# Gate-weighted one-hots made by ScalarE instead of VectorE, and the scalings of the delta rule over four jobs, in a two-block model kernel

## The chip, the cores and the metric

The kernel runs on one core of a Trainium2 chip. The metric is the device time of one execution in microseconds (us).

## The reference

The reference is a forward pass over 512 tokens of width 1024: a block with chunked attention, a state-space mixer, memory attention and a product-key expert layer, then two hybrid layers, each with a state-space (SSD) mixer, latent attention, a gated delta rule and a feed-forward part. Two parts matter here. In the expert layer each token has, for 8 heads, the 16 best pairs of keys (a, b), each with a gate; expert 128 a + b is a row of two tables of 16384 rows:

```
e = jnp.take_along_axis(cidx, pos, axis=-1)
g = jax.nn.softmax(top, axis=-1)
act = jax.nn.gelu(jnp.einsum('thkd,td->thk', u_tab[e], xb), approximate=False)
w = (g * act).astype(xb.dtype)
return jnp.einsum('thk,thkd->td', w, v_tab[e])
```

In the delta rule each of 8 heads solves a triangular system per chunk, with v and k scaled by per-token factors as right-hand sides:

```
kb = k * beta[..., None]
a_mat = jnp.where(strict, jnp.einsum('bhcld,bhcmd->bhclm', kb, k) * decay, 0.0)
rhs = jnp.concatenate([v * beta[..., None], kb * jnp.exp(g)[..., None]], axis=-1)
sol = lax.linalg.triangular_solve(a_mat + jnp.eye(L, dtype=jnp.float32), rhs,
                                  left_side=True, lower=True)
```

## The kernel before

Every stage is written as one program per engine; the order on an engine is that of the code, and engines wait for each other on semaphores. Large products are done in three passes over numbers split into a high and a low part (`product`, L102 to L106): ScalarE makes the high part of a weight tile (L541), VectorE or GpSimd the low part (L553, L562).

**Experts** (`choose_and_dot`). The first 128 tokens gather the rows of their experts; VectorE multiplies those rows with the tokens (`row_dot`, L2018). For the other 384 tokens all 128 tiles of the table are multiplied with the tokens (a "dot": 8 chunks of 3 matmuls of 384 columns), and the result goes through Gelu on ScalarE (`after_dot`, L1889, preceded by the cast of the high part of the tile two dots on). What gate a token gives each of the 16384 experts is made by TensorE, token by token, as the product of two one-hot matrices (L1851): `hotB` marks the second key of each of the token's 128 pairs, `hotA` marks the first key and carries the gate. Tokens go in groups of 4; `HOTS = 2` groups have buffers. There are three blocks of 128 such tokens, so 3 x 32 groups. In each block VectorE first chooses (top 16 and indices) while TensorE does 13 or 14 dots; then TensorE transposes keys and gates, ScalarE copies them out (L1907: `first`, `second`, `gateT`), TensorE does one more dot, and then the gate stretch begins: a group's four gate products, five chunks of dots, the next group, and so on. Beside it VectorE makes both one-hots of a group, then one `row_dot`, and where a dot is due the low part of a weight tile; ScalarE copies each group's result out (`fill`, L1894) and does `after_dot` when a dot is complete, five times in eight groups.

**Delta rule** (`delta_rule`), run for two halves of four heads in each of two layers, so four times. The triangular inverse is built by 24 jobs (6 levels, 4 heads). Job j on TensorE is `w(j + 1)`, `v(j)` (L3031), `turn_back(j - 1)`; ScalarE copies the result of `w` (L3159, `Wb`), which `v` waits for; VectorE does three operations (L3245, L3215, L3250). From job 4 on, each four jobs also carry one head's other work: eight transposes of its v and k (`turn`, L3043), v scaled by ScalarE (`vb`, L3166, four 128x128 tiles), k decayed by VectorE (`kd`, L3257), k scaled by ScalarE (`kb`, L3173, four tiles, shown as writing hT; it waits for `kd`, which reads the same transposed k), and q scaled by VectorE (`qg`, L3259).

Of the kernel before, what the change touches and what calls it, by code (L numbers as in the profile page):

```python
# [11 lines left out]
ALU = mybir.AluOpType  # L12
# [1697 lines left out]
def choose_and_dot(nc, dram, weights, xnH, xnL, iota, room, qT, keys, hT, scratch, banks, ident, spare, rstd, pairs, A, act_pair):  # L1710
# [7 lines left out]
    with ExitStack() as held:  # L1718
        def sb(name, shape, dt=F32):
            return held.enter_context(nc.sbuf_tensor(name, shape, dt))  # L1720
        first, second, gateT = spare[:, 0, :], spare[:, 1, :], rstd
        hotA, hotB = sb("first_hot", [P, HOTS, TOKENS, PK]), sb("second_hot", [P, HOTS, TOKENS, PK])
        s1 = nc.alloc_sbuf_tensor_at("pair_scores", [P, 2 * PH, PK], F32, offset=SCORES_AT)
        sv = sb("key_top", [P, 2 * PH, TOP])
        si = sb("key_index", [P, 2 * PH, TOP], U32)
# [47 lines left out]
        first_high, first_low = (part[:, 0, :] for part in act_pair)  # L1773
        names = [f"act{u}_stored" for u in range(4)] + ["early_loaded", "early_weighed", "early_high"]
        with stage(nc, "spilled scored kept dve_step logits exps gates_ready turned laid hot used tokens_done block_filled "
                       "activated block_stored x_turned x_laid rows_ready rows_used pairs_activated " + " ".join(names)) as (
                block, spilled, scored, kept, dve_step, logits, exps, gates_ready, turned, laid, hot, used, tokens_done, filled,
                activated, block_stored, x_turned, x_laid, rows_ready, rows_used, pairs_activated, *act_stored, early_loaded, early_weighed, early_high):

            @block.sync  # L1780
            def _(sp):
# [37 lines left out]
            def _(pe):  # L1819
# [25 lines left out]

                def gates(m):
                    pe.wait_ge(hot, m + 1)
                    if m >= 4:
                        pe.wait_ge(filled, m - 3)
                    for k in range(TOKENS):  # L1850
                        last = nc.tensor.matmul(banks[2 + m % 4][:, k * P:(k + 1) * P], hotB[:, m % HOTS, k, :], hotA[:, m % HOTS, k, :],  # L1851
                                                start=True, stop=True)
                    last.then_inc(tokens_done, 1)
# [17 lines left out]
            def _(act):  # L1871
# [12 lines left out]
                def after_dot(n):  # L1884
# [3 lines left out]
                        act.wait_ge(act_stored[n % 4], 16 * (n // 4))  # L1888
                    nc.scalar.activation(A[:, n % 4, :], banks[n % 2][:, 0:DENSE], ACT.Gelu).then_inc(activated, 1)  # L1889

                def fill(t, g):
                    m = place[t, g]
                    act.wait_ge(tokens_done, m + 1)
                    nc.scalar.copy(G[:, :, TOKENS * g:TOKENS * g + TOKENS],  # L1894
                                   banks[2 + m % 4].rearrange("p (t i) -> p i t", i=PK)).then_inc(filled, 1)
# [3 lines left out]
                for t in range(TT):  # L1899
                    for k in range(EARLY_DOTS[t]):  # L1900
                        after_dot(first_dot[t] + k)
                        if k == 9:
                            act.wait_ge(logits, t + 1)
                            nc.scalar.activation(tab[:, 2, :], tab[:, 2, :], ACT.Exp).then_inc(exps, 1)
                    act.wait_ge(turned, t + 1)
                    for k, dst in enumerate((first, second, gateT)):
                        nc.scalar.copy(dst[:, t * P:(t + 1) * P], banks[6][:, k * P:(k + 1) * P]).then_inc(laid, 1)  # L1907
                    after_dot(first_dot[t] + EARLY_DOTS[t])
                    if t in blocks[1:]:
                        act.wait_ge(block_stored, 16 * PARTS * blocks.index(t))  # L1910
                    done = 0
                    for g in groups_of(t):
                        fill(t, g)
                        while (done + 1) * DC <= (g + 1 - groups_of(t)[0]) * chunks_beside(t):
                            after_dot(gate_dot[t] + done)
                            done += 1
# [30 lines left out]
            def _(dve):  # L1947
# [73 lines left out]
                for t in range(TT):  # L2021
                    choose(t)
                    dve.wait_ge(laid, 3 * t + 3)
                    lows = [i for i in on_vector if gate_dot[t] < i - 1 < first_dot[t + 1]]
                    for g in groups_of(t):
                        m = place[t, g]
                        if m >= HOTS:
                            dve.wait_ge(tokens_done, m - HOTS + 1)
                        n = t * P + g * TOKENS
                        for k in range(TOKENS):  # L2030
                            v.tensor_scalar(hotA[:, m % HOTS, k, :], iota, first[:, n + k:n + k + 1], gateT[:, n + k:n + k + 1],
                                            ALU.is_equal, ALU.mult)
                        v.tensor_tensor(hotB[:, m % HOTS], iota.unsqueeze(1).to_broadcast([P, TOKENS, PK]), bc(second[:, n:n + TOKENS], PK),
                                        ALU.is_equal).then_inc(hot, 1)
                        row_dot(row_behind[m])
                        while lows and (lows[0] - 1 - gate_dot[t]) * DC <= (g - groups_of(t)[0]) * chunks_beside(t):
                            weights.split_low(dve, v, DC, base + lows.pop(0))
                    for i in lows:
                        weights.split_low(dve, v, DC, base + i)
# [865 lines left out]
def delta_rule(nc, dram, psum, layer, yT, vT, small, cum, row_parts, pick, smallN, cumN, col, cst, ones, ring, weights, rstd, banks, ident, scratch, tools,  # L2905
# [3 lines left out]
    with ExitStack() as held:  # L2909
# [56 lines left out]
        for hb in range(2):  # L2966
# [6 lines left out]
            first_bank = (2, 3, 0, 6)  # L2973
            with stage(nc, "rows_spread products_done masked exps ends_done dve_step banks_used ends_exp odd_turned packed halves_loaded "
                           "pool_step firsts_by_pool first_by_dve kbs_ready level_ready w_done w_copied v_done updated t_turned t_copied "
                           "kv_turned v_scaled k_decayed k_scaled n_turned n_made m_made odd_made solved u_copied wt_copied "
                           "state_ready ws_done v_new_ready o_done ds_done o_copied decayed") as (
                    block, spread, products, masked, exps, ends, dve_step, used, ends_exp, odd_turned, packed, halves_loaded,
                    pool_step, firsts_by_pool, first_by_dve, kbs_ready, level_ready, w_done, w_copied, v_done, updated, t_turned, t_copied,
                    turned, v_scaled, k_decayed, k_scaled, n_turned, n_made, m_made, odd_made, solved, u_copied, wt_copied,  # L2980
                    state_ready, ws_done, v_new, o_done, ds_done, o_copied, decayed):

                @block.sync
# [8 lines left out]
                def _(pe):  # L2992
# [38 lines left out]
                            last = nc.tensor.matmul(banks[4 + j % 2][:, p * P:(p + 1) * P], second_half(x)[:, p, :], Wb[j % 2][:, p, :], start=True, stop=True)  # L3031
                        last.then_inc(v_done, 1)

                    def turn(x):
                        if x:
                            pe.wait_ge(v_scaled, x)
                            pe.wait_ge(k_scaled, x)
                        else:
                            pe.wait_ge(t_copied, B4)
                        for n, src in enumerate((vT[:, heads[x]], xp[:, 4 + heads[x] // 2])):  # L3040
                            for t in range(TT):
                                s = slice(t * P, (t + 1) * P)
                                last = nc.tensor.transpose(banks[6 + n][:, s], src[:, s], ident)  # L3043
                        last.then_inc(turned, 1)

                    def turn_back(j):
                        pe.wait_ge(updated, j + 1)
# [25 lines left out]
                    for j in range(total):  # L3073
                        if j == 0:
                            turn_first(B4 - 1)
                        if j + 1 < total:
                            w(j + 1)
                        if j >= 4 and j % 4 == 0 and j // 4 <= B4:
                            turn(j // 4 - 1)
                        v(j)  # L3080
                        if j >= 1:
                            turn_back(j - 1)
# [58 lines left out]
                def _(act):  # L3141
# [13 lines left out]
                    for j in range(total):  # L3155
# [5 lines left out]
                        if 0 <= x < B4:  # L3161
                            h = heads[x]
                            if step == 0:
                                act.wait_ge(turned, x + 1)
                                for t in range(TT):
                                    last = nc.scalar.activation(vb[:, x, t, :], tiles4(banks[6])[:, t, :], ACT.Copy,  # L3166
                                                                scale=smallN[:, t, BETA_ROWS + h:BETA_ROWS + h + 1])
                                last.then_inc(v_scaled, 1)
                            if step == 1:
                                act.wait_ge(k_decayed, x + 1)  # L3170
                                act.wait_ge(kbs_ready, 1)
                                for t in range(TT):
                                    last = nc.scalar.activation(kb[:, x, t, :], tiles4(banks[7])[:, t, :], ACT.Copy, scale=kbs[:, t, x:x + 1])  # L3173
                                last.then_inc(k_scaled, 1)

                    for x in range(B4):
                        act.wait_ge(solved, x + 1)
# [8 lines left out]
                def _(dve):  # L3186
# [56 lines left out]
                    for j, (k, x) in enumerate(jobs):  # L3243
# [8 lines left out]
                            v.tensor_tensor(final(x, 1), inverse(x), half_mask(LEVELS), ALU.mult).then_inc(odd_made, 1)  # L3252
                        y, step = divmod(j - 5, 4)
                        if 0 <= y < B4:
                            if step == 0:
                                dve.wait_ge(turned, y + 1)
                                v.tensor_tensor(kd[:, y], tiles4(banks[7]), bc(g_end[:, y, :], P), ALU.mult).then_inc(k_decayed, 1)  # L3257
                            if step == 2:
                                v.scalar_tensor_tensor(qg[:, y, :], xp[:, heads[y] // 2, 0:T], GDN_SCALE, eg[:, y].rearrange("p t n -> p (t n)"),  # L3259
                                                       ALU.mult, ALU.mult)  # L3260
                    turned_half(total - 1)
# [237 lines left out]
```

## Time and profile before

| | |
|---|---|
| median of 3 runs (lowest, highest) | 4693.05 us (4687.57, 4697.0) |
| profiled execution | 4697.76 us, of which its span is 4695.7 us |
| TensorE busy | 4484.2 us (95%) |
| VectorE busy | 3126.7 us (67%) |
| ScalarE busy | 1712.0 us (36%) |
| GpSimd busy | 970.1 us (21%) |
| mean granted TensorE clock | 0.984 of full speed |

The shares are means over many stages. The gate stretches run from about 872 to 984 us, 1047 to 1159 us and 1223 to 1334 us of the span; the four solves of the delta rule begin at about 2083, 2171, 3456 and 3544 us.

### The profile page before, as it was taken

What the parts mean: (1) busy time and instruction counts of PE and PEld (TensorE: products, weight loads), DVE (VectorE), ACT (ScalarE), POOL (GpSimd) and SP (SyncE); (2) the same over time, 40 slices, a digit from 0 to 9 for tenths busy, and PEclk for the clock granted to TensorE, in tenths of its full rate; (3) what the DMA queues carried; (4) which work ended last, traced back from release to release, by engine and by line L of the source; (5) the groups of instructions that cost most, each with busy time, mean ns of one, the idle gap of its engine ahead of it and who ended that gap; (6) DMA issues with size and microseconds to landing.
All of it is one profiled execution on the core that took longest, in us unless ns stands there. A gap on an engine that the chain in (4) does not pass through costs nothing. (4 is left out here: it accounts for less than half of the span.)

```text
span 4695.7 us, 60725 instructions
## 1 busy us (share of the span) xinstructions
PE 4484.2 (95%) x23048; PEld 3821.8 (81%) x23048; DVE 3126.7 (67%) x5382; ACT 1712.0 (36%) x2853; POOL 970.1 (21%) x934
## 2 busy tenths in 40 slices
PE   9889899999999999988999999999988999999999
PEld 7428689999999999877777778888877777878887
DVE  6576757899978888876555665533776655665443
ACT  4414433334333333433333343422423424353332
POOL 4661005664633333022000011000022010020000
PEclk9999999999999999989999999999999999999999
DMA  3002125798989999410222213233201221313332
GB/s 117 27 36 93 52 90 164 254 304 278 308 294 354 335 340 338 141 35 19 86 70 66 77 50 114 93 96 98 90 5 46 86 80 41 94 46 111 100 95 81
DMA packets 236465, 610.74 MB, mean 130 GB/s; under 512 B 23312, under 2 KB 108560, under 8 KB 235024
## 3 DMA queue, kind: packets, MB, share of 16 engines
q1 hardware_dynamic: 199312, 472.62, 31.4%
q0 software_dynamic: 36864, 134.23, 7.9%
q8 instruction: 185, 3.03, 0.3%
q14 instruction: 104, 0.85, 0.1%
HBM read 557.22 MB, written 49.55 MB: 129 GB/s over the span
## 5 line engine op out<-in xcount | busy, mean ns | idle before, releaser
L553 DVE TENSOR_TENSOR weight_low<-ring,weight_high 128x1024 fp32r<-128x1024 f32 (+2 forms) x648 | 759.9, 1173 | 940.3 <-PE banks L106 888.5
L541 ACT CAST weight_high<-ring 128x1024 fp32r<-128x1024 f32 (+2 forms) x728 | 730.0, 1004 | 541.8 <-PE banks L106 530.7
L104 PE MATMUL banks<-x_high,weight_high 128*128 128x512 f32 x1856 | 758.0, 408 | 30.1 <-DVE weight_low L553 17.0
L106 PE MATMUL banks<-x_high,weight_low 128*128 128x512 f32 x1856 | 726.5, 391 | 0.0
L105 PE MATMUL banks<-x_low,weight_high 128*128 128x512 f32 x1856 | 726.4, 391 | 0.0
L104 PEld LDWEIGHTS banks<-x_high,weight_high 128*128 128x128 f32 x1856 | 350.7, 189 | 122.5 <-issue 26.8
L553 POOL TENSOR_TENSOR weight_low<-ring,weight_high 128x1024 fp32r<-128x1024 f32 (+1 forms) x22 | 50.4, 2295 | 1927.6 <-PE banks L106 1844.9
L105 PEld LDWEIGHTS banks<-x_low,weight_high 128*128 128x128 f32 x1856 | 351.0, 189 | 82.1 <-issue 10.6
L106 PEld LDWEIGHTS banks<-x_high,weight_low 128*128 128x128 f32 x1856 | 350.4, 189 | 74.7
L104 PE MATMUL banks<-xn_high,weight_high 128*128 128x384 f32 x1024 | 353.6, 345 | 16.4 <-POOL weight_low L562 15.7
L105 PE MATMUL banks<-xn_low,weight_high 128*128 128x384 f32 x1024 | 343.1, 335 | 0.0
L106 PE MATMUL banks<-xn_high,weight_low 128*128 128x384 f32 x1024 | 343.1, 335 | 0.0
L104 PE MATMUL banks<-act_high,weight_high 128*128 128x384 f32 x688 | 233.1, 339 | 2.3 <-PEq L61 2.3
L106 PE MATMUL banks<-act_high,weight_low 128*128 128x384 f32 x688 | 232.4, 338 | 0.0
L105 PE MATMUL banks<-act_low,weight_high 128*128 128x384 f32 x688 | 232.4, 338 | 0.0
L1700 POOL DMA_INDIRECT rows_v<-in_peer_v,pair_rows x128 | 152.2, 1189 | 369.1 <-DVE pair_sum L2204 327.4
L1700 POOL DMA_INDIRECT scratch<-in_peer_u_rows,pair_rows x128 | 172.1, 1344 | 225.4 <-DVE pair_weight L2018 214.3
L104 PEld LDWEIGHTS banks<-xn_high,weight_high 128*128 128x128 f32 x1024 | 193.1, 189 | 22.4 <-POOL weight_low L562 21.5
L562 POOL TENSOR_TENSOR weight_low<-ring,weight_high 128x256 fp32r<-128x256 f32 x232 | 193.1, 865 | 59.0 <-PE banks L106 58.7
L104 PE MATMUL banks<-up_high,weight_high 128*128 128x512 f32 x512 | 199.2, 389 | 0.0
L105 PE MATMUL banks<-up_low,weight_high 128*128 128x512 f32 x512 | 199.2, 389 | 0.0
L106 PE MATMUL banks<-up_high,weight_low 128*128 128x512 f32 x512 | 199.2, 389 | 0.0
(679 smaller groups left out, 9707.3 us busy)
## 6 DMA issues: line engine op xcount, KB each, us to landing
ring<-in_peer_u SPq DMA_DIRECT2D x128, 512.0 KB, 4.6
ring<-in_peer_v SPq DMA_DIRECT2D x128, 512.0 KB, 5.5
ring<-in_w_up SPq DMA_DIRECT2D x64, 512.0 KB, 3.6
ring<-in_w_down SPq DMA_DIRECT2D x64, 512.0 KB, 3.5
ring<-in_w_gate SPq DMA_DIRECT2D x48, 512.0 KB, 3.6
acts<-dot_act SPq DMA_DIRECT2D x124, 192.0 KB, 4.0
activations<-acts SPq DMA_DIRECT2D x124, 192.0 KB, 5.6
ring<-in_w_gdn_in SPq DMA_DIRECT2D x34, 512.0 KB, 3.6
```

What stands on the lines that cost most here:

```text
L104: nc.tensor.matmul(out, w_high, x_high, start=start, stop=False)
L105: nc.tensor.matmul(out, w_high, x_low, start=False, stop=False)
L106: return nc.tensor.matmul(out, w_low, x_high, start=False, stop=stop)
L541: self.nc.scalar.copy(self.wH[:, g % HIGHS, 0:kc * P], self.ring[:, g % SLOTS, 0:kc * P]).then_inc(self.high_made, 1)
L553: ops.tensor_tensor(self.wL[:, g % LOWS, 0:kc * P], self.ring[:, g % SLOTS, 0:kc * P], self.wH[:, g % HIGHS, 0:kc * P].bitcast(F32), ALU.s ...
L562: last = ops.tensor_tensor(self.wL[:, g % LOWS, w], self.ring[:, g % SLOTS, w], self.wH[:, g % HIGHS, w].bitcast(F32), ALU.subtract)
L1700: self.nc.gpsimd.indirect_dma_start(out, None, table, where).then_inc(self.loaded[row_home(k, turn)], 16)
```

## The change

In the gate stretches VectorE no longer makes `hotA`. ScalarE makes it in two passes: first the distance |i - key| of each position from the token's key (Abs, with the negated key as bias), then relu(gate - gate x distance), which is the gate at distance 0 and 0 elsewhere (Relu, with the negated gate as scale and the gate as bias). Keys and gates are negated once per block (two operations). The first two groups of a block are built right after the copies of L1907; group g + 2 is built behind `fill` of group g. In the delta rule the eight transposes are dealt out four and four over two jobs, and the scalings of v and k two tiles at a time over four jobs; `kd` and `qg` each stand one job later.

```diff
+                def build(t, g):
+                    m, n = place[t, g], g * TOKENS
+                    for k in range(TOKENS):
+                        last = nc.scalar.activation(hotA[:, m % HOTS, k, :], iota, ACT.Abs, bias=offsets[:, n + k:n + k + 1])
+                    last.then_inc(distances, 1)
+                    act.wait_ge(distances, m + 1)
+                    for k in range(TOKENS):
+                        last = nc.scalar.activation(hotA[:, m % HOTS, k, :], hotA[:, m % HOTS, k, :], ACT.Relu, scale=negated[:, n + k:n + k + 1],
+                                                    bias=gateT[:, t * P + n + k:t * P + n + k + 1])
+                    last.then_inc(first_ready, 1)
...
+                        nc.scalar.mul(offsets, banks[6][:, 0:P], -1.0).then_inc(laid_aside, 1)
+                        nc.scalar.mul(negated, banks[6][:, 2 * P:3 * P], -1.0).then_inc(laid_aside, 1)
...
                         fill(t, g)
+                        if g + HOTS in groups_of(t):
+                            build(t, g + HOTS)
...
-                        for k in range(TOKENS):
-                            v.tensor_scalar(hotA[:, m % HOTS, k, :], iota, first[:, n + k:n + k + 1], gateT[:, n + k:n + k + 1],
-                                            ALU.is_equal, ALU.mult)
...
-                        if j >= 4 and j % 4 == 0 and j // 4 <= B4:
-                            turn(j // 4 - 1)
+                        x, step = divmod(j - 4, 4)
+                        if 0 <= x < B4 and step == 0:
+                            turn_v(x)
+                        if 0 <= x < B4 and step == 1:
+                            turn_k(x)
...
-                                act.wait_ge(turned, x + 1)
-                                for t in range(TT):
+                                act.wait_ge(v_turned, x + 1)
+                            if step == 2:
+                                act.wait_ge(k_decayed, x + 1)
+                                act.wait_ge(kbs_ready, 1)
+                            for t in (2 * (step % 2), 2 * (step % 2) + 1):
+                                if step < 2:
                                     last = nc.scalar.activation(vb[:, x, t, :], tiles4(banks[6])[:, t, :], ACT.Copy,
...
-                            if step == 0:
-                                dve.wait_ge(turned, y + 1)
+                            if step == 1:
+                                dve.wait_ge(k_turned, y + 1)
...
-                            if step == 2:
+                            if step == 3:
                                 v.scalar_tensor_tensor(qg[:, y, :], xp[:, heads[y] // 2, 0:T], GDN_SCALE, eg[:, y].rearrange("p t n -> p (t n)"),
```

The first place is ScalarE's row where a gate stretch begins. Before, the copies of the transposed keys and gates (spare, rstd) are followed at once by the cast of a weight tile, and then come fills (gate_block) and dots:

```order
L1907 COPY spare<-banks 128x128 x2
L1907 COPY rstd<-banks 128x128
L541 CAST weight_high<-ring 128x1024
L1889 ACTIVATE dot_act<-banks 128x384
L1894 COPY gate_block<-banks 128x128x4 x2
L541 CAST weight_high<-ring 128x1024
```

In the change the same place reads as follows (L1896 is the Abs, L1900 the Relu; lines are those of the changed kernel):

```order
L1920 COPY spare<-banks 128x128 x2
L1920 COPY rstd<-banks 128x128
L1922 ACTIVATE spare<-banks 128x128
L1923 ACTIVATE spare<-banks 128x128
L1896 ACTIVATE first_hot<-iota,spare 128x128 x4
L1900 ACTIVATE first_hot<-first_hot,rstd,spare 128x128 x4
L1896 ACTIVATE first_hot<-iota,spare 128x128 x4
L1900 ACTIVATE first_hot<-first_hot,rstd,spare 128x128 x4
L541 CAST weight_high<-ring 128x1024
L1891 ACTIVATE dot_act<-banks 128x384
L1907 COPY gate_block<-banks 128x128x4
L1896 ACTIVATE first_hot<-iota,spare 128x128 x4
```

Two negations and sixteen activations have come ahead of the cast, and eight activations follow each fill.

The second place is ScalarE's row in the loop of jobs of the delta rule, at its first heads (the copies into ring are `Wb`, those into hT are `kb`). Before:

```order
L3159 COPY ring<-banks 128x256 x6
L3166 ACTIVATE gdn_vb<-banks,smallN 128x128 x4
L3159 COPY ring<-banks 128x256
L3173 ACTIVATE hT<-banks,gdn_kbs 128x128 x4
L3159 COPY ring<-banks 128x256 x3
L3166 ACTIVATE gdn_vb<-banks,smallN 128x128 x4
```

In the change:

```order
L3187 COPY ring<-banks 128x256 x6
L3198 ACTIVATE gdn_vb<-banks,smallN 128x128 x2
L3187 COPY ring<-banks 128x256
L3198 ACTIVATE gdn_vb<-banks,smallN 128x128 x2
L3187 COPY ring<-banks 128x256
L3201 ACTIVATE hT<-banks,gdn_kbs 128x128 x2
L3187 COPY ring<-banks 128x256
L3201 ACTIVATE hT<-banks,gdn_kbs 128x128 x2
```

There are now two scalings between neighbouring copies where there were four and, twice in a head, none; the first scaling of k stands one copy later.

The third place is TensorE's row in the same loop (L3031 is `v`, L3051 `turn_back`, L3018 `w`). Before, all eight transposes stand ahead of one `v`:

```order
L3018 MATMUL banks<-scratch,ring 128x128 x2
L3043 MATMUL banks<-ident,gdn_v 128x128 x4
L3043 MATMUL banks<-ident,gdn_qk 128x128 x4
L3031 MATMUL banks<-ring,gdn_Tt 128x128 x2
L3051 MATMUL banks<-ident,scratch 128x128 x2
L3018 MATMUL banks<-scratch,ring 128x128 x2
```

In the change (`v` is L3050, `turn_back` L3076, `w` L3037):

```order
L3037 MATMUL banks<-scratch,ring 128x128 x2
L3060 MATMUL banks<-ident,gdn_v 128x128 x4
L3050 MATMUL banks<-ring,gdn_Tt 128x128 x2
L3076 MATMUL banks<-ident,scratch 128x128 x2
L3037 MATMUL banks<-scratch,ring 128x128 x2
L3068 MATMUL banks<-ident,gdn_qk 128x128 x4
```

The transposes of k have moved behind one `v`, ahead of the next.

## Rows read from the trace of the kernel before

**Rows 1.** Busy time by stretch: us, then busy (instructions) of PE, PEld, DVE, ACT, POOL.

```profile
1060.00:1100.00 40.00, 40.00 (x264) 40.00 (x263) 40.00 (x88) 17.86 (x28) 15.99 (x12) 1.00 0.84 281
1100.00:1140.00 40.00, 40.00 (x266) 40.00 (x266) 40.00 (x87) 16.41 (x26) 16.17 (x12) 1.00 0.86 283
```

**Rows 2.** Timeline of PE, second gate stretch: start, duration; groups 0, 1, 3, 4, 31.

```profile
1047.37 1.05 PE L1851 MATMUL banks<-first_hot,second_hot 128*128 128x128 f32 x8
...
1051.48 1.16 PE L1851 MATMUL banks<-first_hot,second_hot 128*128 128x128 f32 x8 [0.45 <-DVE second_hot L2033]
...
1058.60 1.05 PE L1851 MATMUL banks<-first_hot,second_hot 128*128 128x128 f32 x8
...
1062.10 1.05 PE L1851 MATMUL banks<-first_hot,second_hot 128*128 128x128 f32 x8
...
1156.42 1.05 PE L1851 MATMUL banks<-first_hot,second_hot 128*128 128x128 f32 x8
```

**Rows 3.** Who TensorE waited for from 740 to 1400: total us, times, longest.

```profile
PE banks L104 <- POOL weight_low L562: 15.7, 14, 2.6
...
PE banks L1851 <- DVE second_hot L2033: 1.8, 4, 0.7
```

**Rows 4.** Timeline of ACT in the same stretch, from the copies of keys and gates.

```profile
1043.74 0.30 ACT L1907 COPY rstd<-banks 128x128 f32<-128x128 f32 x1
1043.90 1.08 ACT L541 CAST weight_high<-ring 128x1024 fp32r<-128x1024 f32 x1
...
1059.69 0.59 ACT L1894 COPY gate_block<-banks 128x512 f32<-128x512 f32 x1 [2.90 <-PE banks L1851]
1060.18 1.06 ACT L541 CAST weight_high<-ring 128x1024 fp32r<-128x1024 f32 x1
1061.13 0.50 ACT L1889 ACTIVATE dot_act<-banks 128x384 f32<-128x384 f32 x1
```

**Rows 5.** Groups of ACT by shape, whole span: count, busy us, mean ns, idle before.

```profile
L1123 ACT ACTIVATE mla_probs<-scratch,spare 128x128 f32<-128x128 f32 x16 | 6.4, 402 | 8.9 <-DVE spare L1090 8.6
L609 ACT ACTIVATE mem_high<-qkT,vec 128x256 fp32r<-128x256 f32 x8 | 3.3, 496 | 1.0 <-PEq L61 1.0
L423 ACT ACTIVATE uT<-qkT 128x256 f32<-128x256 f32 x8 | 2.9, 407 | 0.0
L1907 ACT COPY spare<-banks 128x128 f32<-128x128 f32 x8 | 1.7, 272 | 0.0
L1904 ACT ACTIVATE to_turn<-to_turn 128x128 f32<-128x128 f32 x4 | 1.2, 311 | 0.0
L3166 ACT ACTIVATE gdn_vb<-banks,smallN 128x128 f32<-128x128 f32 x64 | 18.3, 368 | 10.6 <-PE banks L3043 10.6
L3173 ACT ACTIVATE hT<-banks,gdn_kbs 128x128 f32<-128x128 f32 x64 | 18.3, 368 | 33.8 <-DVE gdn_kd L3257 33.8
```

**Rows 6.** Groups of DVE from 868 to 1335 us, same columns.

```profile
L2031 DVE TENSOR_SCALAR first_hot<-iota,spare,rstd 128x128 f32<-128x128 f32 x384 | 122.8, 391 | 26.0 <-ACT rstd L1907 26.0
```

**Rows 7.** Timeline of one solve of the delta rule, the first two heads.

```profile
2087.05 0.60 PE L3043 MATMUL banks<-ident,gdn_v 128*128 128x128 f32 x4
...
2087.48 0.60 PE L3043 MATMUL banks<-ident,gdn_qk 128*128 128x128 f32 x4
2087.92 0.61 PE L3031 MATMUL banks<-ring,gdn_Tt 128*128 128x128 f32 x4
...
2090.68 0.68 DVE L3257 TENSOR_TENSOR gdn_kd<-banks,gdn_end 128x512 f32<-128x512 f32 x1
...
2091.40 1.14 ACT L3173 ACTIVATE hT<-banks,gdn_kbs 128x128 f32<-128x128 f32 x4 [1.80 <-DVE gdn_kd L3257]
...
2092.42 0.66 ACT L3159 COPY ring<-banks 128x256 f32<-128x256 f32 x2
2092.86 0.71 PE L3031 MATMUL banks<-ring,gdn_Tt 128*128 128x128 f32 x4 [1.44 <-ACT ring L3159]
...
2094.61 1.22 DVE L3259 SCALAR_TENSOR_TENSOR gdn_qg<-gdn_qk,hT 128x512 f32<-128x512 f32 x1
```

**Rows 8.** Who TensorE waited for over the whole span.

```profile
PE banks L3031 <- ACT ring L3159: 27.0, 16, 1.9
```

More of the change, by code:

```diff
@@ L1722, in choose_and_dot @@
         hotA, hotB = sb("first_hot", [P, HOTS, TOKENS, PK]), sb("second_hot", [P, HOTS, TOKENS, PK])
+        offsets, negated = first[:, 0:P], second[:, 0:P]
         s1 = nc.alloc_sbuf_tensor_at("pair_scores", [P, 2 * PH, PK], F32, offset=SCORES_AT)
@@ L1775, in choose_and_dot @@
         with stage(nc, "spilled scored kept dve_step logits exps gates_ready turned laid hot used tokens_done block_filled "
-                       "activated block_stored x_turned x_laid rows_ready rows_used pairs_activated " + " ".join(names)) as (
+                       "activated distances_made first_hot_ready laid_aside block_stored x_turned x_laid rows_ready rows_used pairs_activated " + " ".join(names)) as (
                 block, spilled, scored, kept, dve_step, logits, exps, gates_ready, turned, laid, hot, used, tokens_done, filled,
-                activated, block_stored, x_turned, x_laid, rows_ready, rows_used, pairs_activated, *act_stored, early_loaded, early_weighed, early_high):
+                activated, distances, first_ready, laid_aside, block_stored, x_turned, x_laid, rows_ready, rows_used, pairs_activated, *act_stored, early_loaded, early_weighed, early_high):
             @block.sync
@@ L1847, in gates @@
                     pe.wait_ge(hot, m + 1)
+                    pe.wait_ge(first_ready, m + 1)
                     if m >= 4:
@@ L1907, in _ @@
                         nc.scalar.copy(dst[:, t * P:(t + 1) * P], banks[6][:, k * P:(k + 1) * P]).then_inc(laid, 1)
+                    if groups_of(t):
+                        nc.scalar.mul(offsets, banks[6][:, 0:P], -1.0).then_inc(laid_aside, 1)
+                        nc.scalar.mul(negated, banks[6][:, 2 * P:3 * P], -1.0).then_inc(laid_aside, 1)
+                        act.wait_ge(laid_aside, 2 * blocks.index(t) + 2)
+                        act.wait_ge(laid, 3 * t + 3)
+                        for g in groups_of(t)[:HOTS]:
+                            build(t, g)
                     after_dot(first_dot[t] + EARLY_DOTS[t])
@@ L2975, in delta_rule @@
                            "pool_step firsts_by_pool first_by_dve kbs_ready level_ready w_done w_copied v_done updated t_turned t_copied "
-                           "kv_turned v_scaled k_decayed k_scaled n_turned n_made m_made odd_made solved u_copied wt_copied "
+                           "v_turned k_turned v_scaled k_decayed k_scaled n_turned n_made m_made odd_made solved u_copied wt_copied "
                            "state_ready ws_done v_new_ready o_done ds_done o_copied decayed") as (
@@ L2979, in delta_rule @@
                     pool_step, firsts_by_pool, first_by_dve, kbs_ready, level_ready, w_done, w_copied, v_done, updated, t_turned, t_copied,
-                    turned, v_scaled, k_decayed, k_scaled, n_turned, n_made, m_made, odd_made, solved, u_copied, wt_copied,
+                    v_turned, k_turned, v_scaled, k_decayed, k_scaled, n_turned, n_made, m_made, odd_made, solved, u_copied, wt_copied,
                     state_ready, ws_done, v_new, o_done, ds_done, o_copied, decayed):
@@ L3032, in v, with turn_v, turn_k @@
                         last.then_inc(v_done, 1)
-                    def turn(x):
+                    def turn_v(x):
                         if x:
-                            pe.wait_ge(v_scaled, x)
-                            pe.wait_ge(k_scaled, x)
+                            pe.wait_ge(v_scaled, 2 * x)
                         else:
                             pe.wait_ge(t_copied, B4)
-                        for n, src in enumerate((vT[:, heads[x]], xp[:, 4 + heads[x] // 2])):
-                            for t in range(TT):
-                                s = slice(t * P, (t + 1) * P)
-                                last = nc.tensor.transpose(banks[6 + n][:, s], src[:, s], ident)
-                        last.then_inc(turned, 1)
+                        for t in range(TT):
+                            s = slice(t * P, (t + 1) * P)
+                            last = nc.tensor.transpose(banks[6][:, s], vT[:, heads[x], s], ident)
+                        last.then_inc(v_turned, 1)
+                    def turn_k(x):
+                        if x:
+                            pe.wait_ge(k_scaled, 2 * x)
+                        for t in range(TT):
+                            s = slice(t * P, (t + 1) * P)
+                            last = nc.tensor.transpose(banks[7][:, s], xp[:, 4 + heads[x] // 2, s], ident)
+                        last.then_inc(k_turned, 1)
                     def turn_back(j):
@@ L3163, in _ @@
                             if step == 0:
-                                act.wait_ge(turned, x + 1)
-                                for t in range(TT):
+                                act.wait_ge(v_turned, x + 1)
[4 more added lines that the diff above has]
+                                if step < 2:
                                     last = nc.scalar.activation(vb[:, x, t, :], tiles4(banks[6])[:, t, :], ACT.Copy,
                                                                 scale=smallN[:, t, BETA_ROWS + h:BETA_ROWS + h + 1])
[L3168 to L3172, printed above, removed]
+                                else:
                                     last = nc.scalar.activation(kb[:, x, t, :], tiles4(banks[7])[:, t, :], ACT.Copy, scale=kbs[:, t, x:x + 1])
-                                last.then_inc(k_scaled, 1)
+                            last.then_inc(v_scaled if step < 2 else k_scaled, 1)
                     for x in range(B4):
```

## The prediction

> **What bounds the kernel now.** I read the busy time by stretch first, then TensorE's timeline and its waits, then the rows of the engine that gets the new work. In a gate stretch TensorE and VectorE are both busy for 40.00 of 40 us, ScalarE for 16.4 to 17.9 [rows 1]. Two full engines leave open which one sets the pace. The timeline tells: the gate products of groups 3 and 4 begin at 1058.60 and 1062.10, 3.50 us apart, and no idle time stands before them; only group 1 waits, 0.45 us, for VectorE's one-hots [rows 2]. Over all the dots and gates from 740 to 1400 us TensorE waits 1.8 us for one-hots and 15.7 us for GpSimd's low parts, which the change doesn't touch [rows 3]. So TensorE sets the pace of 3.5 us a group, and VectorE keeps up with it without slack. From the first gate products of a block to the last it is 1156.42 - 1047.37 = 109.05 us for 31 steps. In the delta rule it is otherwise: there TensorE waits 27.0 us for ScalarE's copies `Wb` in 16 waits, one for each head of the four solves [rows 8].
>
> **What leaves VectorE.** 384 operations with 122.8 us of busy time [rows 6], 1.28 us a group. I cost this at nothing gained but the few waits in 109.05 us: TensorE stays busy without a gap, so an earlier one-hot only makes VectorE wait for a free buffer. Its `row_dot` and low parts then have 1.28 us of room in each 3.5.
>
> **What ScalarE gets.** Per group four Abs with one pointer operand (a bias per partition), then four Relu with two (scale and bias), both 128x128 and SBUF to SBUF. What does such an instruction hold the engine for? The same shape from SBUF takes 402 ns with one pointer operand (L1123) and 311 ns with none (L1904); at 256 columns it is 496 against 407 (L609, L423), and out of PSUM 368 against 272 (L3166, L1907) [rows 5]. A pointer operand thus costs 0.09 us in all three pairs. Instructions behind each other overlap: the fill of 0.59 us is followed by the cast 0.49 us after its start, the cast of 1.06 by Gelu after 0.95 [rows 4], and four scalings of 0.368 take 1.14 us [rows 7], (1.14 - 0.368) / 3 = 0.257 from start to start. That is 0.10 to 0.11 of overlap, so an Abs holds the engine for 0.402 - 0.10 = 0.30 us.
>
> The trace has no activation with two pointers. The bounds are: the second is free (Relu 0.30), or it costs what the first does (0.39). I take 0.39, since the 0.09 was the same whether scale or bias was the pointer (L3166 and L609 a scale, L1123 a bias), which looks like a price per operand read. A lower bound for both kinds is the scaling out of PSUM, 0.257, though its source is another memory.
>
> The Relus wait for the last Abs to have written: the overlap of 0.10 is lost, and a release costs about 0.04 (`kd` ends at 2090.68 + 0.68 = 2091.36, `kb` begins at 2091.40 [rows 7]). A build is then 4 x 0.30 + 0.14 + 4 x 0.39 = 2.90 us.
>
> The Trainium skill, "ScalarE: Activation LUTs", section "What ACT_TABLE_LOAD costs", states 186 ns + 0.833 ns a column, about 93 ns more for each pointer operand, and an overlap of about 93 ns. The trace agrees for one pointer (0.09 us); no row has two. By the page a build would be 4 x 0.293 + 0.14 + 4 x 0.386 = 2.86 us, and the sum below 4 us smaller. The same page's "Rules for kernel authors" says to use VectorE rather than ScalarE for relu and its like, which speaks against this change; here VectorE's operation does compare and gate in one pass of 0.39 us, and ScalarE needs two.
>
> **ScalarE as the bound.** Beside builds ScalarE has a fill per group, 0.49 us, and five times in eight groups cast and Gelu, 0.95 + (0.50 - 0.11) = 1.34 [rows 4]. Per group: 0.49 + 2.90 + 5/8 x 1.34 = 4.23 us, against TensorE's 3.50. ScalarE becomes the bound. From the end of build 0 to the end of build 31 there lie 31 builds (89.9 us), 30 fills (14.7) and 19 dots (one ahead of the first fill, 18 behind groups 1 to 28; 25.5): 130.1 us. Nothing in it waits for TensorE: a fill needs the products of a group whose one-hots were ready two builds ago. The start is hidden: the copies end at 1043.90 [rows 4], two negations (0.272 - 0.10 = 0.17 each [rows 5]) and a drain of 0.14 bring 1044.38, build 0 then ends at 1047.28, and TensorE comes to the products at 1047.37, having one dot to do meanwhile. That cover has 0.1 us left; what build 0 takes longer would be lost three times. What is late next: the cast of a weight tile stands behind a build, VectorE's low part behind the cast, and TensorE's dot behind that, but both follow ScalarE's pace and cost no more than it. So a block loses 130.1 - 109.05 = 21.0 us, and **three blocks 63 us**. If the second pointer is free, a build is 2.54 and a block loses 9.9; at 0.257 for all eight it is 2.20 and nothing is lost (108.4 us).
>
> **Delta rule.** Before, `kd` follows three operations of its job, `kb` waits for `kd`, four scalings follow, and only then the copy that `v` needs: `kd` 2090.68, `kb` 2091.40, copy 2092.42, `v` 2092.86, which had waited 1.44 us [rows 7]. In the change all of this stands one job later, so `kd`'s wait stays. Two things shorten the wait: two scalings stand ahead of the copy and not four, 2 x 0.257 = 0.51 us less; and the `v` that is late is now the one behind the next head's four transposes, which fill 2087.92 - 2087.48 = 0.44 us of the wait. The number of transposes, scalings, `kd` and `qg` is the same. Each of 16 waits (mean 27.0 / 16 = 1.69 us) becomes 0.95 us shorter: **15 us less**. The bounds are nothing, if VectorE (whose `qg` takes 1.22 us and now stands in the job of that late `v`) is as late as ScalarE was, and 27.0 us, all of the waiting [rows 8]. The last head's `turn_k` and `kb` still end three jobs before the loop does.
>
> **Sum.** 63 - 15 = +48 us. The profiled execution took 4697.76 us, 4.7 over the median of 4693.05; on the median I predict 4741 us. About 0.2% (9 us) is what a measurement of this kernel can tell from no change.
>
> **The rivals.**
> - *ScalarE keeps up* (faster). If an activation with pointers holds the engine for only 0.257 us, as out of PSUM, ScalarE needs 3.5 us a group and TensorE keeps its pace; what is left is the delta rule, 4693 - 15 = 4678 us. It decides at a build of 2.2 us. Against it: the SBUF rows, 402 against 368 ns, and the wait between the two passes. Chance 0.1.
> - *The second pointer is free.* 3 x 9.9 - 15 = +15, so 4708 us. For it: no row has two pointers. Against it: the same 0.09 for either operand. Chance 0.13.
> - *The delta rule gains nothing*: VectorE's `kd` and `qg` in neighbouring jobs take the place of the copies. +63, so 4756 us. For it: `qg` of 1.22 us exceeds a job's slack; against it: of 16 waits all are for the copy [rows 8]. Chance 0.1.
> - *VectorE set the pace of the gates*, being full [rows 1], and TensorE speeds up. TensorE has no gap to close [rows 2], so it could win no more than the 1.8 us of waits [rows 3]; I give it no chance of its own.
>
> My forecast has 0.67. The range is 4702 to 4768 us: below lies the free second pointer with a few us more won in the delta rule; above, the delta rule without gain and a drain of 0.3 in place of 0.14 us (0.16 x 31 x 3 = 15, less what is gained). Faster by over 0.2%: 0.09; within 0.2%: 0.07 (part of the free pointer); slower by over 0.2%: 0.84.
>
> **What the profile will show.** If right: in the gate stretches ScalarE is busy throughout, the gate products start 4.2 us apart on average in place of 3.5, and TensorE's waits ahead of them name ScalarE's Relu; Abs takes 0.40 and Relu 0.49 us; VectorE shows gaps of about a third; the last products of a block come 130 us after the first. In the solves TensorE's waits for `Wb` fall from 27 to about 12 us, and the sixteen `kb` waits for `kd` remain. Wrong would be a pace of 3.5 us (ScalarE's price), a Relu as long as an Abs (the pointer), or waits for `Wb` of the old size (the chain).

## The result, and the profile after

| | before | changed |
|---|---|---|
| median | 4695.02 us (4 runs, 4687.57 to 4700.41) | 4743.01 us (4 runs, 4736.96 to 4744.57) |
| profiled execution, its span | 4697.76, 4695.7 us | 4736.96, 4735.2 us |
| ratio, 95% interval | | 1.0092 (1.0072 to 1.0112) |

The change costs 34 to 53 us, 43 by the ratio. Where it goes is seen by comparing the starts of TensorE's matmuls of equal number, of which both kernels have 23048: the 3600th begins 1.7 us earlier than before, the 7200th, behind the gate stretches, 60.2 us later (1502.65 against 1442.43), the 12000th, behind two of the solves of the delta rule, 49.9 us later, the 18400th, behind the other two, 40.0 us, and nothing large comes after that. So the experts lost 62 us and the four solves won some 20 (60.2 - 40.0).

In the second gate stretch the busy times read as follows (columns as in [rows 1], to which they answer):

```profile
1100.00:1140.00 40.00, 35.33 (x222) 33.27 (x223) 25.14 (x37) 39.66 (x99) 9.78 (x10) 1.00 0.78 234
1140.00:1180.00 40.00, 35.48 (x224) 33.43 (x224) 23.53 (x34) 39.67 (x100) 9.48 (x10) 1.00 0.78 238
```

ScalarE, the fourth figure, went from 16.4 to 17.9 up to 39.66 of 40 us; VectorE is idle for 15 us, and TensorE is no longer full, while its clock stays at 1.00. TensorE's gate products in the timeline, the first and the last of the block among them, answer to [rows 2] (the dots between them are left out):

```profile
1065.75 1.13 PE L1853 MATMUL banks<-first_hot,second_hot 128*128 128x128 f32 x8
...
1120.64 1.14 PE L1853 MATMUL banks<-first_hot,second_hot 128*128 128x128 f32 x8
...
1125.28 1.16 PE L1853 MATMUL banks<-first_hot,second_hot 128*128 128x128 f32 x8 [0.89 <-DVE second_hot L2052]
...
1128.90 1.05 PE L1853 MATMUL banks<-first_hot,second_hot 128*128 128x128 f32 x8
...
1133.26 1.16 PE L1853 MATMUL banks<-first_hot,second_hot 128*128 128x128 f32 x8 [0.70 <-DVE second_hot L2052]
...
1195.48 1.05 PE L1853 MATMUL banks<-first_hot,second_hot 128*128 128x128 f32 x8
```

From first to last it is 129.73 us where it was 109.05; in the other two blocks it is 129.64 and 130.10 where it was 109.44 and 109.03. ScalarE's timeline beside it (L1896 Abs, L1900 Relu, L541 cast, L1891 Gelu, L1907 fill) answers to [rows 4]:

```profile
1126.98 0.56 ACT L1907 COPY gate_block<-banks 128x512 f32<-128x512 f32 x1
1127.45 1.28 ACT L1896 ACTIVATE first_hot<-iota,spare 128x128 f32<-128x128 f32 x4
1128.76 1.65 ACT L1900 ACTIVATE first_hot<-first_hot,rstd,spare 128x128 f32<-128x128 f32 x4
1130.32 1.03 ACT L541 CAST weight_high<-ring 128x1024 fp32r<-128x1024 f32 x1
1131.26 0.48 ACT L1891 ACTIVATE dot_act<-banks 128x384 f32<-128x384 f32 x1
1131.63 0.56 ACT L1907 COPY gate_block<-banks 128x512 f32<-128x512 f32 x1
```

No row has an idle time ahead of it. A build takes 1130.32 - 1127.45 = 2.87 us. The groups of ScalarE by shape give the mean time of one activation, 394 ns with one pointer operand and 483 with two:

```profile
L1900 ACT ACTIVATE first_hot<-first_hot,rstd,spare 128x128 f32<-128x128 f32 x384 | 158.5, 483 | 3.2
L1896 ACT ACTIVATE first_hot<-iota,spare 128x128 f32<-128x128 f32 x384 | 122.9, 394 | 0.1
```

What TensorE waited for from 740 to 1480 us (answers to [rows 3]):

```profile
PE banks L1853 <- DVE second_hot L2052: 36.6, 42, 2.1
PE banks L104 <- POOL weight_low L562: 19.5, 17, 2.6
PE banks L104 <- DVE weight_low L553: 6.9, 11, 0.6
```

The wait is for VectorE's second one-hot, though VectorE has room. Its timeline in that place tells why:

```profile
1128.04 0.08 DVE L2040 DVE_READ_ACCUMULATOR2_ANT pair_weight<- 128x1 f32 x1
1131.38 1.23 DVE L553 TENSOR_TENSOR weight_low<-ring,weight_high 128x1024 fp32r<-128x1024 f32 x1 [3.26 <-ACT weight_high L541]
1132.52 0.69 DVE L2052 TENSOR_TENSOR second_hot<-iota,spare 128x512 f32<-128x512 f32 x1
```

VectorE stands for 3.26 us before a low part, for the cast that ScalarE began at 1130.32, behind a build; the one-hot stands behind that low part, and the gate products begin at 1133.26, just after it. The last Relu of the same group had ended earlier, 1.8 to 3.4 us ahead of the products from the fourth group of a block on.

In the delta rule TensorE waits for `Wb` as follows in the first solve (answers to [rows 7] and [rows 8]; over all solves 17.1 us in 16 waits). ScalarE's sixteen waits of `kb` for `kd` remain, 38.8 us where they were 33.8.

```profile
2152.83 0.71 PE L3050 MATMUL banks<-ring,gdn_Tt 128*128 128x128 f32 x4 [0.49 <-ACT ring L3187]
...
2159.74 0.71 PE L3050 MATMUL banks<-ring,gdn_Tt 128*128 128x128 f32 x4 [1.11 <-ACT ring L3187]
...
2166.64 0.71 PE L3050 MATMUL banks<-ring,gdn_Tt 128*128 128x128 f32 x4 [1.11 <-ACT ring L3187]
...
2173.55 0.71 PE L3050 MATMUL banks<-ring,gdn_Tt 128*128 128x128 f32 x4 [1.55 <-ACT ring L3187]
```

Before the change the same four waits were 1.44 (in [rows 7]), 1.93, 1.44 and 1.93 us:

```profile
2100.52 1.22 PE L3031 MATMUL banks<-ring,gdn_Tt 128*128 128x128 f32 x4 [1.93 <-ACT ring L3159]
...
2109.16 0.71 PE L3031 MATMUL banks<-ring,gdn_Tt 128*128 128x128 f32 x4 [1.44 <-ACT ring L3159]
2116.82 0.71 PE L3031 MATMUL banks<-ring,gdn_Tt 128*128 128x128 f32 x4 [1.93 <-ACT ring L3159]
```

The `v` of 2100.52 takes 1.22 us where the others take 0.71: TensorE's granted clock was at half there. Busy times over the jobs of this solve, from its first update (the first of VectorE's operations in a job, L3245, in the change L3273) to its last, of the kernel before and of the change (the sixth figure behind the comma is the granted clock):

```profile
2083.40:2123.50 40.10, 33.30 (x258) 32.04 (x257) 31.43 (x76) 16.39 (x54) 17.50 (x20) 0.91 0.00 1
```

```profile
2142.84:2177.89 35.05, 30.59 (x258) 28.65 (x256) 31.24 (x76) 16.22 (x54) 16.93 (x20) 1.00 0.01 1
```

VectorE's `kd` of the second head, with the operation ahead of it, before and in the change:

```profile
2097.90 0.52 DVE L3250 TENSOR_TENSOR scratch<-scratch,gdn_halves 128x256 f32<-128x256 f32 x1
2098.35 0.68 DVE L3257 TENSOR_TENSOR gdn_kd<-banks,gdn_end 128x512 f32<-128x512 f32 x1
```

```profile
2157.43 0.73 DVE L3278 TENSOR_TENSOR scratch<-scratch,gdn_halves 128x256 f32<-128x256 f32 x1
2158.09 0.68 DVE L3285 TENSOR_TENSOR gdn_kd<-banks,gdn_end 128x512 f32<-128x512 f32 x1
```

### The profile page after: what moved, and what is told of

It reads as the page before. It is cut to its first block and busy times, and to the rows that moved or that the text cites. A ratio compares the mean times of both kernels' runs of the same rounds, so it can differ in the third digit from the quotient of the medians.

```text
span 4735.2 us, 61110 instructions
## 1 busy us (share of the span) xinstructions
PE 4487.9 (95%) x23048; PEld 3805.7 (80%) x23048; DVE 3027.2 (64%) x4998; ACT 1968.5 (42%) x3627; POOL 937.4 (20%) x934
## 5 line engine op out<-in xcount | busy, mean ns | idle before, releaser
L541 ACT CAST weight_high<-ring 128x1024 fp32r<-128x1024 f32 (+2 forms) x728 | 728.8, 1003 | 542.4 <-PE banks L106 528.7
L1700 POOL DMA_INDIRECT scratch<-in_peer_u_rows,pair_rows x128 | 137.1, 1071 | 310.0 <-DVE pair_weight L2040 294.0
```

Of the source, the lines that this page charges most:

```text
L541: self.nc.scalar.copy(self.wH[:, g % HIGHS, 0:kc * P], self.ring[:, g % SLOTS, 0:kc * P]).then_inc(self.high_made, 1)
L1700: self.nc.gpsimd.indirect_dma_start(out, None, table, where).then_inc(self.loaded[row_home(k, turn)], 16)
```

## The experiments

The theory of the experts: ScalarE is full, by the price of its activations with pointer operands, and VectorE's relief is worth nothing. Its rival: not ScalarE's load but the order of queues costs, casts behind builds and one-hots behind casts. In the delta rule: the shorter queue ahead of `Wb` and the transposes in the wait, against the clock. Each difference is a ratio to runs of the kernel before on the same chip.

**The parts by themselves.** `experts_alone` and `delta_alone` are the kernel before with one half of the diff.

> Only the part in the expert layer; the delta rule is as before. In the profile of the full change the experts lost 62 us (TensorE's matmuls of equal number stood 1.7 us earlier ahead of them and 60.2 us later behind them) and the four solves won 21. Both theories of the experts (ScalarE full; or VectorE held up behind casts) say about 4695 + 62 = 4757 us, with 129.6 to 130.1 us from the first gate products of a block to the last. If the two parts helped or hindered each other across stages, the parts would not add up to the whole.

> Only the part in the delta rule; the experts are as before. By the stage count 4695 - 20 = 4675 us, TensorE's waits for Wb at 17 us in place of 27, no stretch of half clock inside the 24 jobs. My forecast of 15 us would be 4680. If the gain in the full change came from somewhere else than these solves, 4695.

`experts_alone` took 4757.17 us, ratio 1.013 (1.0112 to 1.0147), its blocks 129.66, 129.72 and 130.16 us. `delta_alone` took 4676.39 us, ratio 0.9961 (0.9948 to 0.9975), with 17.1 us of waits for `Wb` and, once the clock has risen in a solve, no fall of it within the jobs: it beats both kernels. The effects, +61 and -18 us by the ratios, add up to the whole.

**The price of a pointer operand.**

```diff
-ACT.Relu, scale=negated[:, n + k:n + k + 1],
+ACT.Relu, scale=-1.0,
```

> The Relu takes relu(gate - distance): the scale is the constant -1 and only the bias is a pointer; since no gate is over 1 this is the same one-hot. Price per pointer: Relu falls from 0.483 to 0.393 us, a build by 0.36, a block by 31 x 0.36 = 11 us, three blocks by 33: 4743 - 33 = 4710 us, and the gate products 3.8 us apart. Rival: Relu is longer because it reads what was just written; then its length and the time stay at 4743.

4709.59 us, ratio 1.0027 (1.0017 to 1.0036); blocks 118.53, 118.37 and 118.37 us, 11.1 to 11.7 less, as forecast. ScalarE was still full (39.64 of 40 us from 1100 to 1140), and the shape of the Relu gives the price:

```profile
L1900 ACT ACTIVATE first_hot<-first_hot,rstd x384: 384/387/405, 869.4 to 1358.5; 128x128 f32<-128x128 f32 x192
```

A Relu with one pointer takes 387 ns (median), with two 481. It still reads what was just written, so the second pointer is what cost.

**Half of the load.** `half_builds`: ScalarE builds even groups, VectorE odd ones.

```diff
-                    pe.wait_ge(first_ready, m + 1)
+                    if m % 2 == 0:
+                        pe.wait_ge(first_ready, m // 2 + 1)
...
+                        if m % 2:
+                            for k in range(TOKENS):
+                                v.tensor_scalar(hotA[:, m % HOTS, k, :], iota, first[:, n + k:n + k + 1], gateT[:, n + k:n + k + 1],
```

> ScalarE builds the even groups, VectorE the odd ones as before; delta rule as in the change. ScalarE's work per group is then 0.47 + 2.87 / 2 + 0.83 = 2.74 us, under TensorE's 3.49, and VectorE has 0.5 us a group of room. If ScalarE's fullness was the cost and VectorE's relief is worth nothing, the gate products are 3.5 us apart and the time is that of the delta part alone, 4675 (within 4). If relief of VectorE is worth something, it is below that by more than 5 us; if it is not ScalarE's load but the order of its queue that costs (casts behind builds), the time stays over 4700.

4694.89 us, ratio 0.9992 (0.9982 to 1.0002): a miss, 20 us over the expected 4675 and just under the 4700 at which I would have given it to the rival. Blocks took 113.42, 113.96 and 114.00 us, although ScalarE had room:

```profile
1100.00:1140.00 40.00, 38.97 (x250) 37.52 (x249) 32.99 (x63) 30.68 (x69) 12.70 (x11) 1.00 0.80 253
```

VectorE still stood up to 2.35 us for casts behind a build. Both theories hold, then, each for a part: with half the load three quarters of the loss goes, and the order of the queue seemed to keep the rest.

**The order of the queue.** Two edits were made to the full change and one to the half. `lows_later` puts VectorE's low part behind the next group's one-hot; `cast_first` and `cast_first_half` put ScalarE's cast ahead of the build:

```diff
+                        due = (done + 1) * DC <= (g + 1 - groups_of(t)[0]) * chunks_beside(t)
+                        if due:
+                            weights.split_high(act, DC)
                         if g + HOTS in groups_of(t):
                             build(t, g + HOTS)
```

> The full change, with VectorE's low part of a weight tile one group later, behind the next group's second one-hot, so that this one-hot no longer stands behind a wait for ScalarE's cast. If ScalarE is the bound because it is full (39.66 of 40 us), the pace stays 4.16 us a group and the time 4743 (within 5), and TensorE's waits ahead of the gate products are named after ScalarE's Relu or are smaller with waits for weights in their place. If VectorE's queue was what held TensorE, the products come closer and at least 20 us are won: 4720 or less.

> The full change with the same edit of ScalarE's order. ScalarE is full there (39.7 of 40 us), and its work is the same: 129.6 to 130.1 us a block and 4743 us (within 5). If the casts' place in the queue were what cost in the full change too, it would fall well under 4730.

> As half_builds, but where a dot is due the cast of the weight tile goes ahead of the group's build and not behind it. In half_builds ScalarE was idle for a quarter of the time and a block still took 113.4 to 114.0 us in place of 109.05, with VectorE waiting up to 2.4 us for casts that stood behind a build. If that order of the queue is what cost, blocks return to 109 us and the time to 4695 - 14 = 4681 us or to that of the delta part alone, 4676. If it is something else in the even groups (their one-hots too late, a slower VectorE), blocks stay at 113 us or more.

`lows_later`: 4744.51 us, ratio 1.0095 (1.008 to 1.011), blocks 128.43 to 130.09 us. TensorE's waits for one-hots fell from 36.6 to 3.2 us and those for VectorE's low parts rose to 31.8: the same time waited at another door. `cast_first`: 4737.12 us, ratio 1.0083 (1.0066 to 1.0101), blocks 128.05 to 128.09 us, 1.6 to 2 less, where I had expected no less than 129.6; TensorE's waits there name ScalarE's Gelu (17.5 us in 12) and no one-hot. In both ScalarE stayed full, here `cast_first`:

```profile
1100.00:1140.00 40.00, 35.64 (x222) 32.94 (x221) 23.52 (x36) 39.70 (x99) 10.22 (x10) 1.00 0.71 247
```

`cast_first_half`: 4681.22 us, ratio 0.996 (0.9944 to 0.9975), blocks 108.58, 109.13 and 109.80 us. TensorE and its pace are as before the change, with room on both other engines:

```profile
1100.00:1140.00 40.00, 40.00 (x268) 40.00 (x266) 34.43 (x63) 32.87 (x74) 13.83 (x12) 1.00 0.84 282
```

So in the full change the queue's order decides where the time is waited and nearly nothing of how much; once ScalarE has room, the order is worth 4.2 to 4.8 us a block. VectorE, with 5.6 of 40 us free, has still won nothing over the delta part alone, which was run again beside it:

> The delta part alone beside the two others: 4676 us, as before; the level that VectorE's relief would have to beat.

4677.10 us, ratio 0.9951 (0.9937 to 0.9965).

**The two halves of the delta part**, each against `delta_alone` (ratio 0.9961).

```diff
-                            for t in (2 * (step % 2), 2 * (step % 2) + 1):
+                            for t in range(TT) if step % 2 == 0 else ():
```

> Delta part alone, with the transposes over two jobs, but all four scalings of v in one job and all four of k in one, as before the change. By the chain two more scalings stand ahead of the late copy, 0.51 us in each of 16 heads: 4675 + 8 = 4683 us, and TensorE's waits for Wb grow from 17 to about 25 us. If the gain came from TensorE's clock staying up, the stretches of half clock inside the jobs return and it loses more, about 4690; if from the transposes alone, it stays at 4675.

4690.97 us, ratio 0.9985 (0.9976 to 0.9994), waits for `Wb` 25.3 us. The waits of one solve:

```profile
2093.79 0.71 PE L3031 MATMUL banks<-ring,gdn_Tt 128*128 128x128 f32 x4 [1.00 <-ACT ring L3168]
...
2101.21 0.71 PE L3031 MATMUL banks<-ring,gdn_Tt 128*128 128x128 f32 x4 [1.63 <-ACT ring L3168]
...
2108.64 0.71 PE L3031 MATMUL banks<-ring,gdn_Tt 128*128 128x128 f32 x4 [1.63 <-ACT ring L3168]
...
2116.07 0.71 PE L3031 MATMUL banks<-ring,gdn_Tt 128*128 128x128 f32 x4 [2.07 <-ACT ring L3168]
```

Each is 0.51 or 0.52 us longer than with the scalings halved (0.49, 1.11, 1.11, 1.55), 8 us in all as forecast. The time isn't the 4683 us of that forecast: by the ratios it is 0.24%, some 11 us, over `delta_alone`. The rest is the clock, for which the expectation had named about 4690: behind the last wait of a solve it fell to half, and the next jobs took 1.1 us longer, four times.

```profile
2117.00:2121.50 4.50, 4.50 (x26) 4.28 (x25) 3.55 (x10) 0.74 (x2) 0.00 (x0) 0.62 0.00 0
```

The other half:

```diff
                         if 0 <= x < B4 and step == 0:
                             turn_v(x)
-                        if 0 <= x < B4 and step == 1:
                             turn_k(x)
```

> Delta part alone, with the scalings over four jobs, but the transposes of k right behind those of v. Those of k then wait for the second half of the scalings of k of the head before, which stands behind the late copy: v is later by a copy of 0.25 and two scalings of 0.51 us in three of four heads, 12 x 0.8 = 10 us: 4685. If the place of the transposes does not matter, 4675; if eight transposes fill the wait better than four, 4670.

4687.27 us, ratio 0.9981 (0.9973 to 0.9990), by the ratios 0.2% or some 9 us over `delta_alone`, as forecast. What TensorE waits for in one solve names the mechanism, the transposes (L3049) for the scalings of k:

```profile
PE banks L3049 <- ACT hT L3181: 4.3, 3, 1.6
```

Over the four solves these are 17.3 us, while the waits for `Wb` fall from 17.1 to 6.2 us, one in each solve.

## Why the prediction was right, and where it was off

- **ScalarE becomes the bound**: right, and shown. It was full; taking 0.09 us off each Relu gave time back in proportion, and halving its builds gave back three quarters of the loss. The build was 2.87 us (forecast 2.90), the Relu 0.483 (0.49), a block lost 20.2 to 21.1 us (21.0), the three 62 (63).
- **The second pointer costs what the first does**: right (`one_pointer`); the rival with a free one is out.
- **VectorE's relief is worth nothing**: right. With half of the one-hots taken from it and ScalarE not in the way the blocks take 109 us, what they took before.
- **What is late next**: half right. I named the chain from build to cast to low part to TensorE and wrote that it costs no more than ScalarE's pace. That held for the full change (`lows_later`, `cast_first`), but I expected TensorE's waits to name the Relu; they name VectorE's second one-hot, queued behind the low part. And the chain has a price of its own as soon as ScalarE is not full, 14 us in `half_builds`.
- **The delta rule**: the mechanism held in full for the first head of a solve alone, and the term of 15 us was too small; it was 18 to 23. It came as near as that by two errors that offset each other. The waits fell by only 9.9 us. The first head shows the forecast 0.95 (1.44 to 0.49). Of the others two things were overlooked. Behind a solve's last head no transposes of a next one fill the wait (1.93 to 1.55). And from the second head on VectorE comes later to `kd`, 1.32 us after its job's update instead of 1.00 to 1.11: the operation ahead of it takes 0.73 us there, where it took 0.41 to 0.53 before. Why it takes longer, and what makes the rest of the 0.62 us by which these waits exceed the first, wasn't tried. What more than made up for it was not in my sum: TensorE's clock, once it has risen, no longer falls within the jobs (0.91 to 1.00 in the first solve). Before, the jobs behind the first fall took 5.92 us (2.83 and 3.09 between updates) where the same two of the first and the third head, without a fall, took 4.46 and 4.48. Counted in this way over the jobs behind them, the seven falls of the four solves cost 8.4 us by my estimate, 1.5 each behind the second head and 0.8 each behind the last. With the 9.9 us of waits that is 18.3 of the 18.5 us by which the time from first to last update fell, summed over the four solves.
- **The sum**: +48 forecast; the parts alone make +43, as does the ratio of the whole. The 63 us of the experts are right by their mechanism, the 15 of the delta rule in part by luck. That the median fell within 2 us of the forecast owes something to the spread of the runs.

## What to carry to other kernels

Before work is moved to an engine that looks idle, price it there per instruction, its operands and the wait between dependent passes included, and add it to what that engine does in that stage: ScalarE was busy for 16.4 to 17.9 of 40 us in this stage, which left 22 to 24, and at TensorE's pace of 3.50 us a group it got 11.4 builds of 2.87 us, 33 us: room for some 70%. An engine that is full beside another full one gains nothing by relief when the other has no gaps. Where an in-order engine gets long new work, put what others wait for ahead of it; the name of a wait may be that of the last link, far from the engine that is full.

## What was not expected of the hardware

In the solves TensorE's clock fell to its lower level (1.2 GHz) behind waits of 1.93 to 2.07 us, while behind those of 1.63 us and less of the same loop it stayed at 2.4. In `scalings_whole` it fell behind all four waits of 2.06 and 2.07 us; before the change it fell behind seven of the eight of 1.93 and 1.94, at the earliest as `v` began, at the latest 1.4 us later. Behind the last one of the third solve, which ended at 3490.97, it did not. So the length of a wait alone doesn't decide it. The profile before, behind the last wait of the first solve and of the third (columns as in [rows 1]):

```profile
2117.00:2121.50 4.50, 4.50 (x27) 4.50 (x27) 2.95 (x8) 0.78 (x3) 1.09 (x1) 0.62 0.00 0
3491.00:3495.50 4.50, 4.08 (x35) 3.89 (x36) 3.78 (x9) 1.19 (x4) 0.97 (x1) 1.00 0.02 5
```

A wait that is shortened by half a microsecond can so be worth about one more: in `scalings_whole` the fall cost 1.1 us a solve. The clock also is at the lower level when a solve begins and rises 0.7 to 4.1 us after its first `v`, not at the same place in each profile: the second solve took 36.45 us from first to last update in `delta_alone` and 35.08 in `delta_alone_again`, the same kernel.
